# Two score tiles under one Exp in a sparse-attention layer

### Which function is being tuned?

```python
s_c = einsum('bgrqd,bgcd->bgrqc', qb, kc) * scale + bias_c          # compressed
p_c = where(valid_c, softmax(where(valid_c, s_c, NEG_INF)), 0.0)
o_c = einsum('bgrqc,bgcd->bgrqd', p_c, vc)
imp = einsum('bgrqc,cn->bgqn', p_c, overlap)
_, idx = lax.top_k(imp, top_n)                                      # 16 key blocks of 64
...
s_s = einsum('bgrqd,bgqmd->bgrqm', qb, k_sel) * scale + bias_s      # selected
o_s = einsum('bgrqm,bgqmd->bgrqd', softmax(s_s), v_sel)
...
s_w = einsum('bgrqd,bgkd->bgrqk', qb, kwb) * scale + bias_w         # window of 512
o_w = einsum('bgrqk,bgkd->bgrqd', softmax(s_w), vwb)
return gb[..., 0:1] * o_c + gb[..., 1:2] * o_s + gb[..., 2:3] * o_w
```

### What was edited?

Scores go to one PSUM tensor of four banks, two slots of two. Two units fill a slot; then one Exp covers both banks and writes a buffer of 1024 columns, of which there are three. The value products of a pair are put off by one pair. A near unit closes an open pair and takes a slot for itself, as does the end of each phase. The transposed mask, which had its own bank in bf16, goes to a slot in float32 and is put off by 10 ticks, and a tick now comes once per pair.

```diff
@@ -775,7 +775,7 @@
             for s in range(2):
                 for g in range(2):
                     OP("dve", lambda e, s=s, g=g: e.memset(QTz[s][g][:], 0.0), writes=[f"QTz{s}{g}"])
-            Pb = [sbt(p2, f"Pb{i}", [128, 512], BF16) for i in range(5)]
+            Pp = [sbt(p2, f"Pp{i}", [128, 2, 512], BF16) for i in range(3)]
             tmpb = [sbt(p2, f"tmpb{i}", [128, 512], F32) for i in range(2)]
             ocn = [sbt(p2, f"ocn{s}", [128, 8, 64], F32) for s in range(2)]
             osn = sbt(p2, "osn", [128, 8, 64], F32)
@@ -796,38 +796,63 @@
             tacc = sbt(p2, "tacc", [128, 8, 64], F32)
             mixn = sbt(p2, "mixn", [128, 512], BF16)
 
-            ST = [pst(p2, f"ST{i}", [128, 512], F32) for i in range(3)]
+            STp = pst(p2, "STp", [128, 4, 512], F32)
             YY = pst(p2, "YY", [128, 2, 512], F32)
             OSp = pst(p2, "OSp", [128, 512], F32)
             OWp = pst(p2, "OWp", [128, 512], F32)
-            TT = pst(p2, "TT", [128, 128], BF16)
-            rot = {"st": 0, "p": 0, "t": 0}
+            rot = {"sp": 0, "pp": 0, "t": 0}
 
             def nxt(kind, n):
                 rot[kind] = (rot[kind] + 1) % n
                 return rot[kind]
 
-            def s_tile(lhsT, lkeys, sl, g, second, near_bias):
-                si = nxt("st", 3); st = ST[si]; stk = f"ST{si}"
+            cur = {"slot": None, "items": []}
+
+            def s_mm(bank, stk, lhsT, lkeys, sl, g, second):
                 qk = f"QTz{sl}{g}"
                 extras = [] if second is None else (second if isinstance(second, list) else [second])
-                OP("pe", lambda e: e.matmul(st[:], lhsT=lhsT, rhs=QTz[sl][g][:].rearrange("p r q -> p (r q)"),
+                OP("pe", lambda e: e.matmul(STp[:, bank, :], lhsT=lhsT, rhs=QTz[sl][g][:].rearrange("p r q -> p (r q)"),
                                             start=True, stop=(not extras)), reads=lkeys + [qk], writes=[stk])
                 for xi, (l2, r2, k2) in enumerate(extras):
-                    OP("pe", lambda e, l2=l2, r2=r2, xi=xi: e.matmul(st[:], lhsT=l2, rhs=r2, start=False,
+                    OP("pe", lambda e, l2=l2, r2=r2, xi=xi: e.matmul(STp[:, bank, :], lhsT=l2, rhs=r2, start=False,
                                                                      stop=(xi == len(extras) - 1)), reads=k2, writes=[stk])
-                pi = nxt("p", 5); P = Pb[pi]; pk_ = f"Pb{pi}"
-                if near_bias is None:
-                    OP("act", lambda e: e.activation(out=P[:], in_=st[:], func=AF.Exp, scale=0.125), reads=[stk], writes=[pk_])
-                else:
+
+            def close_pair():
+                if cur["slot"] is None:
+                    return
+                slot = cur["slot"]; items = cur["items"]; n = len(items)
+                cur["slot"] = None; cur["items"] = []
+                stk = f"STp{slot}"
+                pp = nxt("pp", 3); P = Pp[pp]; pk_ = f"Pp{pp}"
+                OP("act", lambda e: e.activation(out=P[:, 0:n, :], in_=STp[:, 2 * slot:2 * slot + n, :], func=AF.Exp, scale=0.125),
+                   reads=[stk], writes=[pk_])
+                tick()
+                pend_pv.append([1, lambda: [pv(P[:, idx, :], pk_, *a_) for idx, pvl in enumerate(items) for a_ in pvl]])
+
+            def unit(s_args, pv_list):
+                lhsT, lkeys, sl, g, second, near_bias = s_args
+                if near_bias is not None:
+                    close_pair()
+                    slot = nxt("sp", 2); stk = f"STp{slot}"
+                    s_mm(2 * slot, stk, lhsT, lkeys, sl, g, second)
+                    pp = nxt("pp", 3); P = Pp[pp]; pk_ = f"Pp{pp}"
                     bap, bkey = near_bias
                     ti = nxt("t", 2); tb = tmpb[ti]; tk_ = f"tmpb{ti}"
                     OP("dve", lambda e: e.scalar_tensor_tensor(out=tb[:].rearrange("p (r q) -> p r q", r=4),
-                                                               in0=st[:].rearrange("p (r q) -> p r q", r=4), scalar=0.125,
+                                                               in0=STp[:, 2 * slot, :].rearrange("p (r q) -> p r q", r=4), scalar=0.125,
                                                                in1=bap, op0=ALU.mult, op1=ALU.add),
                        reads=[stk, bkey], writes=[tk_])
-                    OP("act", lambda e: e.activation(out=P[:], in_=tb[:], func=AF.Exp), reads=[tk_], writes=[pk_])
-                return P, pk_
+                    OP("act", lambda e: e.activation(out=P[:, 0, :], in_=tb[:], func=AF.Exp), reads=[tk_], writes=[pk_])
+                    tick()
+                    pend_pv.append([1, lambda: [pv(P[:, 0, :], pk_, *a_) for a_ in pv_list]])
+                    return
+                if cur["slot"] is None:
+                    cur["slot"] = nxt("sp", 2)
+                slot = cur["slot"]
+                s_mm(2 * slot + len(cur["items"]), f"STp{slot}", lhsT, lkeys, sl, g, second)
+                cur["items"].append(pv_list)
+                if len(cur["items"]) == 2:
+                    close_pair()
 
             def pv(P, pk_, acc_ps, akey, width, rhs, rkeys, first):
                 for r in range(4):
@@ -846,15 +871,11 @@
                         q_.pop(0)[1]()
 
             def flush_all():
+                close_pair()
                 while pend_pv or pend_late:
                     for q_ in (pend_pv, pend_late):
                         while q_:
                             q_.pop(0)[1]()
-
-            def unit(s_args, pv_list):
-                P, pk_ = s_tile(*s_args)
-                tick()
-                pend_pv.append([2, lambda: [pv(P, pk_, *a_) for a_ in pv_list]])
 
             mqs = [[sbt(p2, f"mq{s_}{g}", [128, 128], BF16) for g in range(2)] for s_ in range(2)]
             gts = [sbt(p2, f"gt{s_}", [128, 24], F32) for s_ in range(2)]
@@ -890,12 +911,15 @@
 
             def maskbuild(i, g, sl):
                 mqk = f"mq{sl}{g}"; mqb = mqs[sl][g]
-                OP("pe", lambda e: e.transpose(TT[:], mqb[:], identb[:]), reads=[mqk, "identb"], writes=["TT"])
-                OP("dve", lambda e: e.tensor_copy(out=MnR[sl][g][:], in_=TT[:].unsqueeze(1).to_broadcast([128, 4, 128])),
-                   reads=["TT"], writes=[f"MnR{sl}{g}"])
-                OP("dve", lambda e: e.tensor_tensor(out=MnT[sl][g][:], in0=TT[:].unsqueeze(1).to_broadcast([128, 4, 128]),
+                slot = nxt("sp", 2); stk = f"STp{slot}"
+                TTv = STp[:, 2 * slot, 0:128]
+                OP("pe", lambda e: e.matmul(TTv, lhsT=mqb[:], rhs=identb[:], start=True, stop=True),
+                   reads=[mqk, "identb"], writes=[stk])
+                OP("dve", lambda e: e.tensor_copy(out=MnR[sl][g][:], in_=TTv.unsqueeze(1).to_broadcast([128, 4, 128])),
+                   reads=[stk], writes=[f"MnR{sl}{g}"])
+                OP("dve", lambda e: e.tensor_tensor(out=MnT[sl][g][:], in0=TTv.unsqueeze(1).to_broadcast([128, 4, 128]),
                                                     in1=c8b[:, 4 * g:4 * g + 4].unsqueeze(2).to_broadcast([128, 4, 128]),
-                                                    op=ALU.add), reads=["TT", "c8b"], writes=[f"MnT{sl}{g}"])
+                                                    op=ALU.add), reads=[stk, "c8b"], writes=[f"MnT{sl}{g}"])
 
             def stageA_load(i):
                 sl = i % 2
@@ -928,8 +952,9 @@
                     unit(sargs, [(OC, "YY0", 65, vcA[:, j, g, :], ["vcA"], first),
                                  (U, "YY1", 128, ovlb[:, j, :], ["ovlb"], first)])
                     first = False
-                pend_pv.append([2, lambda: finalizeA(i, g, sl)])
-                pend_late.append([20, lambda: maskbuild(i, g, sl), i])
+                close_pair()
+                pend_pv.append([1, lambda: finalizeA(i, g, sl)])
+                pend_late.append([10, lambda: maskbuild(i, g, sl), i])
 
             def finalizeB1(g, psx, key, dst, dk):
                 v = psx[:, 0:260].rearrange("p (r d) -> p r d", r=4)
@@ -980,7 +1006,8 @@
                                                    (identb[:], bnL[:, dd, 4 * g:4 * g + 4, :], ["identb", "bnL"])], None)
                     unit(sargs, [(OSp, "OSp", 65, Vs[:, j, g, :], [], first)])
                     first = False
-                pend_pv.append([2, lambda: finalizeB1(g, OSp, "OSp", osn, "osn")])
+                close_pair()
+                pend_pv.append([1, lambda: finalizeB1(g, OSp, "OSp", osn, "osn")])
                 first = True
                 for j in range(max(0, i - 4), i + 1):
                     dd = i - j
@@ -995,7 +1022,8 @@
                                                    (identb[:], bnL[:, dd, 4 * g:4 * g + 4, :], ["identb", "bnL"])], None)
                     unit(sargs, [(OWp, "OWp", 65, Vw[:, j, g, :], [], first)])
                     first = False
-                pend_pv.append([2, lambda: finalizeB1(g, OWp, "OWp", own, "own")])
+                close_pair()
```

(3 more changed lines are left out.)

### What does the profiler show before the change?

How to read it: one execution, slowest core, us unless ns; L and a number is a source line. 1 busy time by engine, 2 the same in 40 slices (tenths; PEclk the granted TensorE clock), 3 DMA queues, 4 the chain that set the end, 5 groups by cost and what they waited for, 6 DMA issues and landing times.

```text
span 7410.6 us, 129967 instructions; the slowest of 8 cores (7366.2 to 7410.6 us)
## 1 busy us (share of the span) xinstructions
PE 5447.4 (74%) x42026; PEld 2709.0 (37%) x42026; DVE 2414.7 (33%) x5426; ACT 4544.2 (61%) x7893; POOL 1635.8 (22%) x1389
## 2 busy tenths in 40 slices
PE   3665656565716678889999999999999955666665
PEld 1232323232300134444455555555555532222222
DVE  2333333333320154322222221111111104666665
ACT  1444444444410056778888888889898954665665
POOL 1222222222211132221111111111100112444443
PEclk9787877787755589999999999999999987777877
DMA  3111111111131011100000000000000013222221
GB/s 110 42 42 38 43 38 43 36 45 38 36 99 46 21 44 36 36 29 25 23 22 20 18 19 19 19 19 14 19 13 14 14 39 93 77 72 79 77 72 61
DMA packets 208594, 305.60 MB, mean 41 GB/s; under 512 B 85936, under 2 KB 152256, under 8 KB 205632
## 3 DMA queue, kind: packets, MB, share of 16 engines
q1 hardware_dynamic: 207936, 297.30, 12.9%
HBM read 208.29 MB, written 88.93 MB: 40 GB/s over the span
## 4 chain that ended last, share of the span: by engine, by line
PE 57%; ACT 10%; DMA 10%; DVE 8%; issue 8%; POOL 5%; SPq 1%; DVEq 0%; ACTq 0%; POOLq 0%
PE ps_ST L817 16%; PE ps_ST L814 14%; PE ps_OSp L834 7%; PE ps_Y L1096 6%; DMA sb_cmpB<-cmpBias 3%; PE ps_hps L696 3%; DMA sb_xb<-x 3%; PE ps_psA L478 3%; PE ps_psA L435 3%; PE ps_tp L412 1%; POOL sb_rr L1137 1%; DVE sb_tmpb L825 1%; PE ps_YY L834 1%; ACT sb_Pb L829 1%; DVE sb_Sf L576 1%
## 5 line engine op out<-in xcount | busy, mean ns | idle before, releaser
L821 ACT ACTIVATE sb_Pb<-ps_ST 128x512 bf16<-128x512 f32 x4960 | 2775.5, 597 | 283.7 <-PE ps_OSp L834 208.9
L814 PE MATMUL ps_ST<-sb_QTz,sb_KsT 128*128 128x512 bf16 x4160 | 1621.0, 390 | 0.0
L817 PE MATMUL ps_ST<-sb_MnT,sb_Fb 128*128 128x512 bf16 x3906 | 1519.9, 389 | 0.0
L834 PEld LDWEIGHTS ps_OSp<-sb_Vs,sb_Pb 128*128 128x128 bf16 x16640 | 1039.4, 99 | 1096.9 <-issue 945.8
L834 PE MATMUL ps_OSp<-sb_Vs,sb_Pb 128*128 128x65 bf16 x16640 | 1205.0, 195 | 3.3
L435 PE MATMUL ps_psA<-sb_hT,sb_Wb 128*128 128x512 bf16 (+1 forms) x1664 | 476.2, 435 | 407.9 <-ACT sb_qst L446 292.2
L478 PE MATMUL ps_psA<-sb_Wb,sb_hT 128*128 128x512 bf16 (+1 forms) x2048 | 473.9, 377 | 198.9 <-ACT sb_alT L470 97.9
L1096 PE MATMUL ps_Y<-sb_wpgb,sb_rT 128*128 128x512 bf16 x1024 | 344.6, 471 | 172.1 <-DVE sb_gg L1129 109.6
L879 POOL TENSOR_TENSOR sb_t<-sb_imp,sb_Tm 128x128 f32<-128x128 f32 x128 | 55.4, 433 | 1740.8 <-DVE sb_imp L876 1740.8
L936 DVE RECIPROCAL sb_rz<-ps_OSp 128x4 f32<-128x4 f32 x128 | 23.2, 181 | 1276.1 <-PE ps_OSp L834 1243.1
L814 PEld LDWEIGHTS ps_ST<-sb_QTz,sb_KsT 128*128 128x128 bf16 x4160 | 410.6, 99 | 2.2 <-issue 0.8
(11 more groups left out here) (207 smaller groups left out, 8617.9 us busy)
## 6 DMA issues: line engine op xcount, KB each, us to landing
sb_cmpB<-cmpBias SPq DMA_DIRECT2D x70, 512.0 KB, 4.2
sb_xb<-x SPq DMA_DIRECT2D x64, 512.0 KB, 4.1
sb_x<-x SPq DMA_DIRECT2D x64, 512.0 KB, 4.2
out<-sb_hh SPq DMA_DIRECT2D x64, 512.0 KB, 3.0
zn_s<-sb_znst SPq DMA_DIRECT2D x64, 256.0 KB, 2.2
sb_znt<-zn_s SPq DMA_DIRECT2D x64, 256.0 KB, 3.8
sb_wst<-w_in SPq DMA_DIRECT2D x8, 1684.0 KB, 6.9
qT_s<-sb_qst SPq DMA_DIRECT2D x16, 512.0 KB, 3.7
```

What stands on the lines that cost most here:

```text
L814: OP("pe", lambda e: e.matmul(st[:], lhsT=lhsT, rhs=QTz[sl][g][:].rearrange("p r q -> p (r q)"), start=True, stop=(not extras)), reads=lke ...
L817: OP("pe", lambda e, l2=l2, r2=r2, xi=xi: e.matmul(st[:], lhsT=l2, rhs=r2, start=False, stop=(xi == len(extras) - 1)), reads=k2, writes=[stk])
L821: OP("act", lambda e: e.activation(out=P[:], in_=st[:], func=AF.Exp, scale=0.125), reads=[stk], writes=[pk_])
L834: OP("pe", lambda e, r=r: e.matmul(acc_ps[:, r * width:(r + 1) * width], lhsT=P[:, r * 128:(r + 1) * 128], rhs=rhs, start=(first and r == ...
```

### What were the times without the change?

| | before |
|---|---|
| time, median of 2 runs | 7,542.28 us (7,438.0 to 7,646.57) |
| the profiled execution's own time | 7,412.17 us |
| its span | 7,410.6 us |
| TensorE busy | 5,447.4 us (74%) |
| ScalarE busy | 4,544.2 us (61%) |
| VectorE busy | 2,414.7 us (33%) |
| Exp from PSUM, 512 columns | 4,960, 597 ns each |
| granted clock, 4,600 to 5,200 us | 0.98 |

### What did the forecast say?

The prediction took TensorE to bound the long attention stage; its losses of 110, 90 and 40 us, put together as about 230 us on some 7,420, gave 7,640 us, range 7,480 to 7,810.

### Faster or slower?

The kernel now needs 7.3% more time.

The changed kernel takes 8,035.57 us (median of 11 runs, 7,939.12 to 8,099.27) against 7,530.18 (median of 10). The ratio is 1.073, with a 95% interval of 1.065 to 1.082: slower by 7.3%, where 3% was forecast (7,640 on 7,420).

What follows compares the result with a forecast made beforehand.

Steps and rivals of the forecast that it cites:

- TensorE sets the end, and ScalarE time freed is worth nothing: Long attention stage: chain of waits runs through TensorE alone, 0.55 us a tile; fewer Exps free only off-path ScalarE time.
- The same cover of 1.10 us, but a longer wait behind it: Attention stage, each pair: about 1.2 us to the value products against 1.10 of TensorE work; 0.05 us a pair, 110 us.
- Exp starts some hundredths of a microsecond after the score pass ends: Attention stage, hand-over from TensorE to ScalarE: Exp was taken to start some hundredths after the score pass ends.
- Exp over 1,024 columns, 1.03 us: Attention stage, ScalarE: the wide Exp was taken as 1.03 us, from 0.597 for 512 columns and a 1024-column cast of 1.046.
- The mask transpose in a score slot, 90 us: Attention stage: next pair waits for the slot whose Exp just started, about 0.9 us less what it makes up, 128 times.
- The single near tile and the closing of pairs, 40 us: Attention stage, near tile and pair closings: TensorE has less to do before the older Exp is needed, perhaps 0.3 us 128 times.
- The three terms: Attention stage losses: longer wait behind each pair 110 us, mask transpose in a slot 90, near tile and pair closing 40.

### Why the direction was right and the size wrong

**The main cause.** One Exp over two score tiles can start only when both are written, and both tiles' value products can start only when all of it is done. From where TensorE could go on after a pair's last score to that pair's value products it now takes 0.31 us until Exp starts, 1.02 us of Exp and 0.15 us back, 1.48 us; TensorE has 1.10 us of other work in between. So every second pair waits 0.38 us: two pairs take 1.48 + 1.10 = 2.58 us, which is what the trace shows. Per pair that is 0.19 us, and for 2,356 wide Exps an estimate of some 450 us of the 540 by which the attention stage grew. By the same sum the kernel before, with an Exp of 0.60 us, needed 0.31 + 0.60 + 0.15 = 1.06 us against the same 1.10: it just fitted.

With two Exps again, each waiting for its own tile, the attention stage took 3,562 us on core 1, against 4,024 as changed and 3,482 before, and the kernel was 1.2% over the one before instead of 7.3%. A part of that gain is not the wait for both tiles: each bank now comes free by itself, and scores waited 18.5 us for ScalarE to free one, where it was 94.5. With the same two Exps both made to wait for both tiles the kernel was 11.2% over. With one wide Exp and the value products two pairs later it was 2.7% over.

**TensorE sets the end, and ScalarE time freed is worth nothing: right.** ScalarE's busy time fell from 4,544.2 to 4,321.9 us and the kernel became slower. The Trainium skill, "Advanced Engine Details and Errata", section The Read-Write Bubble, tells of a bubble between instructions of ScalarE and VectorE, advises larger tiles against it, and says that one instruction may read several PSUM banks. The trace agrees on the instruction: 1,024 ns for 1,024 columns, against twice 597 ns, and 222 us less in all. What the advice doesn't weigh is that the larger tile is also ready later.

**The same cover of 1.10 us, but a longer wait behind it: right.** The prediction set the time behind a pair's last score against 1.10 us of other work and took half of what is lacking, since the recurrence spans two pairs. With the measured 1.48 us that gives the measured 1.29 us a pair. With separate Exps nothing is lacking, and a pair took 1.10. With the value products two pairs later another limit took over, the slot, at 1.17.

**Exp starts some hundredths of a microsecond after the score pass ends: wrong, and the step that failed.** It was read from one score pass at 4,642.63 us and an Exp at 4,642.88 in the kernel before. That Exp can't be the one of that pass: the record of the pass lasts until 4,643.01. Their neighbours in the same kernel show which pass belongs to which Exp (score passes and Exps, before):

```profile
4640.96 0.38 PE L817 MATMUL ps_ST<-sb_MnT,sb_Fb 128*128 128x512 bf16 x1
...
4641.30 0.38 PE L814 MATMUL ps_ST<-sb_QTz,sb_KsT 128*128 128x512 bf16 x1
...
4641.49 1.16 ACT L821 ACTIVATE sb_Pb<-ps_ST 128x512 bf16<-128x512 f32 x2 [0.26 <-PE ps_OSp L834]
4641.52 0.38 PE L817 MATMUL ps_ST<-sb_MnT,sb_Fb 128*128 128x512 bf16 x1
...
4642.07 0.38 PE L817 MATMUL ps_ST<-sb_MnT,sb_Fb 128*128 128x512 bf16 x1
```

From 4,640.96 to 4,641.49 is 0.53 us, the same as in the changed kernel. The two Exps recorded from 4,641.49 on are those of the passes at 4,640.96 and 4,641.52, so the one at 4,642.88 is that of the pass at 4,642.07, 0.81 us before it; why this one came later than 0.53 us is open. TensorE starts the next pass 0.215 us after the one before it, but the record of a pass lasts 0.38, and Exp starts 0.15 after its end. So 0.31 us stands where a few hundredths were put. What a pair lacks is 0.38 us and not 0.1, and the loss per pair 0.19 and not 0.05: 450 us where 110 were forecast. The Trainium skill, "TensorE: Matmul & The Clock Gate", section Single matmul latency, gives (398 + N) / 2.4 ns for one pass at the full clock, 379 ns for 512 columns. The trace agrees: 379 ns a record. The Trainium skill, "TensorE: Matmul & The Clock Gate", section Back-to-back issue gap, gives about 216 ns from one to the next for a single pass by itself and about 131 ns in a stream with weight loads. The trace shows 0.215 us in such a stream, so it agrees with the first figure and not with the second. Here a chain of work pays the record, and a stream the distance to the next.

**Exp over 1,024 columns, 1.03 us: right**, 1.024 measured.

**The mask transpose in a score slot, 90 us: right in kind, a little low.** With the transpose left out, so that every causal key block is attended, the kernel was 5.8% over the one before instead of 7.3%, some 110 us, with overlapping intervals; the attention stage alone was 135 us shorter on core 1. The next scores wait for the slot whose Exp has just begun (94.5 us in 106 waits, one of them 1.01 us), and, which the prediction did not count, for VectorE to read the mask out of its slot (50.3 us in 28 waits).

**The single near tile and the closing of pairs, 40 us: not measured by itself.** The near tile added nothing that shows: TensorE's waits for Exps ahead of the compressed tiles' value products were 235.3 us before and 162.7 + 69.8 = 232.5 after (core 1). The kernel with separate Exps, which keeps pairs, slots and mask, is only some 90 us over the one before, for mask and boundaries together; its waits for a slot are shorter, though, since each bank comes free by itself.

**The sum.** The three terms, 110, 90 and 40 us, make 240 and not 230, and on 7,420 that is 7,660 us and not 7,640. With 450 in place of 110 it is 8,000, near the measured 8,036.

### What carries over to other kernels?

Before work is merged into fewer, larger instructions on an engine that keeps pace, add up the latency through it, from the last input to the first use, and compare it with what the bottleneck engine can do meanwhile; if it lacks d and the recurrence spans two steps, each step loses d/2. Take the hand-over between engines from a place where the consumer really stood waiting for that producer, and count from the end of the producer's record, not from where its engine takes the next instruction. If a larger instruction is wanted, consumers must be put off further and the buffers increased with them; with the value products put off by two pairs, the score slots were the next limit here.

### What did the runs show of the hardware?

- The hand-over around ScalarE is dear beside the work: 0.15 us from the end of a score pass's record to the start of Exp, and 0.15 us from the end of Exp to the first value matmul (5,001.53 to 5,001.68). With two narrow Exps that both wait for both tiles the first of these was shorter, 0.09 us (score pass at 5,001.99, Exp at 5,002.46).
- The idle time shown for TensorE hid nearly half of the stall before the value products: 0.21 us shown of about 0.38, because the record of the pass before it lasts 0.165 us beyond the point where the next could start. Partly for that reason these waits add up to only 181.6 us in the profile of core 1, where the estimate for all pairs is some 450 us and separate waits gave back 462.
